# Decoder block on eight cores: gate slices block by block, slot scores head by head, and two tokens' latent sums joined to the last pair

## Chip, cores, metric

The kernel runs on the 8 cores of one Trainium2 chip, each with a TensorE (matrix products), a VectorE, a ScalarE, a GpSimd and DMA queues that SyncE and ScalarE fill. The cores exchange nothing. The metric is the device time of the slowest core in microseconds, the median of several executions.

## What is computed

One layer of a hybrid decoder on 1024 tokens of 1024 features, float32. Half of the mixing heads are retention heads, the other half latent attention (MLA): queries and keys meet in a latent space of 128 features, and the softmax's weights sum the latents, which a projection then turns into values. The parts that matter here:

```python
h = rms_norm(x, g_pre_mix)
z = h @ w_in                       # retention q, k, v, gate; MLA c_q, c_kv, k_pe
y_ret = silu(g_r) * group_norm(retention(q_r, k_r, v_r)) * g_ret_gn
y_mla = causal_softmax(q_m, k_m) @ v_m        # 8 heads, v_m = rms_norm(c_kv) @ w_ukv
mix = concat([y_ret, y_mla]) @ w_o
x = x + rms_norm(mix, g_post_mix)
h = rms_norm(x, g_pre_ffn)
u = causal_depthwise_conv(h @ w_up, conv_w, conv_b)     # width 3, 2 x 2816 columns
gate, up = split(u)
f = (gelu(gate) * up) @ w_down
x = x + rms_norm(f, g_post_ffn)
e = (p @ w_ple) * sigmoid(x @ w_ple_gate + b)
x = x + rms_norm(e, g_post_ple)
```

## The kernel before

Each core owns 128 tokens and computes keys, values and latents of all tokens up to its own. As the convolution of width 3 looks two tokens back, a core carries 130 columns (`OWN`): its own 128 and the two in front (`HALO`). Activations are held transposed, features on the partitions, as eight blocks of 128 features (`KD = 8`). Each engine has a program of its own, written out in order by hand; engines meet only through semaphores, and `wait_ge` holds everything behind it on that engine.

Weights come as units of 128 x 1024 floats through a ring of 15 slots that SyncE fills (`unit`, L603 to L606); a unit's DMA waits until the unit 15 places earlier has been used (`unit_done`, or `part_lo` for units that are split into parts). A float32 matmul is two TensorE instructions in the trace; an operand that is split into a high and a low fp32r part takes three products of one instruction each (`PASSES`).

**Retention.** `score_slots(pair)` (L1687) computes the scores of the last two key tiles for the two heads of a pair. The heads lie on partitions 0 to 63 and 64 to 127, so each matmul uses half of the array's rows; the loop goes over tiles outside and heads inside. Pair 0 waits for both halves of the padded queries (`pad_queries` on VectorE, L1270), later pairs for both masks of the pair before (`mask_sT`, L1231).

**Attention.** Eight heads of 128 own queries, and as a ninth round (`n = HEADS`) the 8 x 2 = 16 rows of the two tokens in front. Per round: `score`, softmax on ScalarE, GpSimd divides by the total, TensorE turns the weights (`turn_probs`, L1779), ScalarE copies the high part (L948; L950 for the ninth round, whole and in float32) and VectorE the low part (L1340). `attend(pair)` (L1794) sums the latents for two heads at once: 8 tiles x 3 products of 256 columns in PSUM bank 6, which `copy_av` (L955) brings to `o_lat`. `attend_halo` (L1802) does the same for the 16 rows with 8 float32 matmuls of 16 columns, in the same bank, so behind `copy_av(PAIRS - 1)`; L958 copies it. The value projection (`uv`, L1857) waits for all five copies. Its results go to `mix` by ScalarE (L986) and VectorE (L1367), and the output projection's MLA half waits for those (`y_mla`).

The output projection's retention half (`add_retained`, L1812) is laid between these steps as filling: at the end of attention the order is `turn_probs(HEADS)`, `attend(3)`, blocks 3 and 4 of the second half, `attend_halo`, block 5, value projection, blocks 6 and 7, main part (64 instructions).

**Residual and first feed-forward slices.** Squares of `mix` on ScalarE, their sum over partitions by a matmul with ones, the norm on VectorE. TensorE meanwhile does the `w_ple` product (L1883) and `keep_warm(X1_WAIT)`, four 128x128 matmuls of ones (L1615). The residual `x1` is formed block by block on VectorE and GpSimd; ScalarE multiplies by the gain into `h_own` (L998), and each of the eight blocks is released (`x1_gained`). The projection of gate slice 0 (`project`, L1609) waits for each block; then follow up slice 0, the transposes of `x1` (`turn_x1`, L1892), gate slice 1, the sum of squares of `x1` (`sum_added`, L1601; its input is VectorE's L1182), up slice 1, gate and up slices 2 and 3, and the first down product (`down(0)`, L1905). Behind the sum: ScalarE's logarithm and exponential (L829, L831), VectorE's norm, ScalarE's copies of the turned `x1` and a load of the Gelu table, then for each slice norm (L1411), convolution (L1023, L1424), Gelu, and the split of the down weights (ScalarE L1014 high, VectorE L1415 low). `down(j)` waits for that split. Each further slice is gate, up and down, `DOWN_LAG = 3` behind.

**End.** After the last down product TensorE adds the bias and does `keep_warm(F_WAIT)`, two matmuls of ones, while the residual `x2` is formed (L1469); then it turns `x2` (L1934) and multiplies it with `w_ple_gate` (L1938).

Of the kernel before, what the change touches and what calls it, by code (L numbers as in the profile page):

```python
# [19 lines left out]
P = 128  # L20
# [18 lines left out]
X1_WAIT = 4  # L39
F_WAIT = 2  # L40
# [35 lines left out]

F32 = mybir.dt.float32
# [19 lines left out]
for _j in range(FF_TILES + DOWN_LAG):  # L97
    if _j < FF_TILES:
        FF_ORDER += [("gate", _j), ("up", _j)]
    if _j >= DOWN_LAG:  # L100
        FF_ORDER.append(("down", _j - DOWN_LAG))
# [137 lines left out]
def place(nc, ctx, io):  # L239
# [55 lines left out]
    room = 26624  # L295
# [64 lines left out]
    m.prob_T = [late(f"probs_T{i}", 2 * SEQ, F32R).rearrange("p (t z n) -> p t z n", t=TILES, z=2) for i in range(2)]  # L360
    m.halo_T = late("halo_probs_T", TILES * HEADS * HALO).rearrange("p (t n) -> p t n", t=TILES)
# [125 lines left out]
    s.pT_halo = sem("pT_halo")  # L487
# [276 lines left out]
def scalar_program(act, m):  # L764
# [175 lines left out]
    def copy_probs(n):  # L940
# [4 lines left out]
        for c in range(2):  # L945
# [3 lines left out]
            else:  # L949
                act.activation(m.halo_T[:, tiles, :], src[:, :, 0:HEADS * HALO], ACT.Copy).then_inc(s.pT_halo, 1)  # L950

    def copy_av(pair):
        act.wait_ge(s.av_done, pair + 1)
        if pair < PAIRS:
            act.activation(m.o_lat[:, 2 * pair:2 * pair + 2, HALO:OWN], ps[:, 6, 0:2 * P].rearrange("p (z n) -> p z n", z=2), ACT.Identity,  # L955
                           scale=gain).then_inc(s.av_copied, 1)
        else:
            act.activation(m.o_lat[:, :, 0:HALO], ps[:, 6, 0:HEADS * HALO].rearrange("p (h n) -> p h n", h=HEADS), ACT.Identity,  # L958
# [24 lines left out]
    copy_av(PAIRS)  # L983
# [91 lines left out]
def vector_program(dve, m):  # L1075
# [260 lines left out]
    def copy_probs(n):  # L1336
        for c in range(2):
            src, tiles = ps[:, 4 + c, :].rearrange("p (t n) -> p t n", t=4), slice(4 * c, 4 * c + 4)
            dve.wait_ge(s.pT_hi, 2 * n + c + 1)
            dve.tensor_tensor(m.prob_T[1][:, tiles, n % 2, :], src, m.prob_T[0][:, tiles, n % 2, :].bitcast(F32), ALU.subtract).then_inc(s.pT_lo, 1)  # L1340
# [6 lines left out]
    for n in range(HEADS + 2):  # L1347
# [12 lines left out]
        if 0 <= n - 2 < HEADS:  # L1360
            copy_probs(n - 2)
# [147 lines left out]
def tensor_program(pe, m):  # L1509
# [93 lines left out]
    def project(u, out, acts, blocks=None):  # L1603

        w = take(u).rearrange("p (k c) -> p k c", k=KD)
        for k in range(KD):
            if blocks:
                pe.wait_ge(blocks, k + 1)
# [69 lines left out]
    def score_slots(pair):  # L1678

        if pair == 0:  # L1680
            pe.wait_ge(s.q_ready, 2)
        else:

            pe.wait_ge(s.sT_ready, 2 * pair)
        for tile in range(2):
            for z, (rows, _) in enumerate(head_halves(pair)):
# [96 lines left out]
    def attend(pair):  # L1783

        pe.wait_ge(s.pT_lo, 4 * pair + 4)
# [10 lines left out]
        last.then_inc(s.av_done, 1)  # L1796

    def attend_halo():
# [290 lines left out]
```

## Time and profile before

| | |
|---|---|
| median of 3 runs | 353.61 us (353.03 to 353.74) |
| profiled execution | 352.93 us |
| its span, slowest core (core 3) | 351.4 us |
| spans of all cores | 348.9 to 351.4 us |
| TensorE busy (matmuls) | 339.4 us, 97% |
| VectorE, ScalarE, GpSimd busy | 61%, 45%, 19% |
| DMA read | 67.92 MB, 195 GB/s over the span |

All times in the rows are microseconds from the start of the core's span. The profiled execution took 352.93 us, 1.5 more than the longest span, and lies 0.7 under the median. A line `L1609` is a line of the kernel; PE is TensorE's matmuls, PEld its weight loads, which run ahead of them. The chain of waits is followed back from the last instruction, so what stands in it decided the end.

### The profile page before, as it was taken

Reading aid. Unit: us, or ns where it says so; the run is one execution under the profiler, and the core shown is the slowest. Engines: PE = TensorE matmul, PEld = TensorE weight load, DVE = VectorE, ACT = ScalarE, POOL = GpSimd, SP = SyncE. Lnnn points to the kernel's source line nnn. Section 1 sums busy time; section 2 is a strip of 40 time slices with the busy share of each in tenths; the row PEclk is TensorE's granted clock in tenths of the full one; section 3 lists DMA queues with packets and bytes.
Section 4 is the critical chain, followed back from the end, with each engine's and each line's share of the span. In section 5 each row is a group of like instructions: output and inputs, shape, how many; then the busy total and the mean of one; then the engine's idle time right before and its main releaser. Section 6 shows DMA issues by size and latency. Waiting matters only on the chain.

```text
span 351.4 us, 7410 instructions; the slowest of 8 cores (348.9 to 351.4 us)
## 1 busy us (share of the span) xinstructions
PE 339.4 (97%) x2414; PEld 309.7 (88%) x2414; DVE 216.0 (61%) x474; ACT 157.3 (45%) x328; POOL 68.2 (19%) x105
## 2 busy tenths in 40 slices
PE   6999999999999999999999999999999999999892
PEld 6899889899899999978879997999999999999692
DVE  0699894447313245875658035488876766786864
ACT  3565822423402233853565115455544434464653
POOL 2232675516324170022212000000000000000003
PEclk9899999999999999999999999999999999999898
DMA  6998699332000099980000069999999999995001
GB/s 160 298 336 300 182 323 337 120 119 99 25 0 0 9 292 332 335 309 2 0 4 2 0 214 291 354 278 315 320 330 315 328 313 314 315 323 188 2 1 60
DMA packets 20057, 68.92 MB, mean 196 GB/s; under 512 B 2226, under 2 KB 3634, under 8 KB 20020
## 3 DMA queue, kind: packets, MB, share of 16 engines
q1 hardware_dynamic: 19444, 67.58, 59.7%
q10 hardware_dynamic: 576, 0.87, 0.9%
q8 instruction: 20, 0.33, 0.4%
q14 instruction: 17, 0.14, 0.2%
HBM read 67.92 MB, written 0.52 MB: 195 GB/s over the span
## 4 chain that ended last, share of the span: by engine, by line
PE 83%; issue 5%; DVE 5%; DMA 3%; ACT 2%; SPq 1%; DVEq 0%; POOLq 0%; POOL 0%; ACTq 0%
PE banks L1609 27%; PE banks L1526 22%; PE banks L1905 9%; PE banks L1812 4%; PE banks L1794 3%; PE banks L1938 3%; DMA w_raw<-in_w_kvl 3%; PE banks L1767 3%; PE banks L1779 2%; PE banks L1583 1%; PE banks L1761 1%; PE banks L1883 1%; PE banks L1687 1%; PE banks L1667 1%; DVE rope_cos L1119 1%
## 5 line engine op out<-in xcount | busy, mean ns | idle before, releaser
L1609 PEld LDWEIGHTS banks<-h_own,unit_slot 128*128 128x128 f32 x864 | 100.8, 190 | 2.2 <-issue 0.5
L1609 PE MATMUL banks<-h_own,unit_slot 128*128 128x130 f32 x864 | 101.9, 275 | 0.2
L1526 PE MATMUL banks<-w_kvl,x_part 128*128 128x336 f32 (+1 forms) x504 | 94.1, 346 | 1.6 <-ACT w_kvl L771 1.5
L1526 PEld LDWEIGHTS banks<-w_kvl,x_part 128*128 128x128 f32 x504 | 84.1, 190 | 10.3 <-issue 2.5
L1023 ACT ACTIVATE conv_acc<-up_normed,gains 128x128 f32<-128x128 f32 x44 | 19.3, 487 | 27.3 <-DVE up_normed L1411 27.2
L1905 PE MATMUL banks<-part,ffn_inner 128*128 128x512 f32 x88 | 27.8, 405 | 0.0
L1424 DVE SCALAR_TENSOR_TENSOR conv_acc<-up_normed,gains,conv_acc 128x128 f32<-128x128 f32 x88 | 25.1, 346 | 1.4 <-ACT conv_acc L1023 1.4
L1141 DVE SCALAR_TENSOR_TENSOR rope_products<-banks,rstd_x,rope_cos 128x512 f32<-128x512 f32 x8 | 6.0, 750 | 31.8 <-PE banks L1526 31.4
L802 ACT ACTIVATE lat_raw<-banks,rstd_x 128x160 f32<-128x160 f32 x8 | 3.1, 393 | 48.3 <-PE banks L1526 48.3
L753 POOL TENSOR_TENSOR rstd_row<-total_row,neghalf 128x1 f32<-128x1 f32 x2 | 1.1, 552 | 113.1 <-DVE total_row L1458 113.1
L1082 DVE SCALAR_TENSOR_TENSOR w_kvl<-w_raw,w_kvl 128x592 fp32r<-128x592 f32 x16 | 14.6, 926 | 11.8 <-ACT w_kvl L771 11.8
L744 POOL TENSOR_SCALAR probs<-probs,inverse 128x1024 f32<-128x1024 f32 (+1 forms) x9 | 10.0, 1117 | 52.8 <-DVE inverse L1334 52.8
L1014 ACT ACTIVATE part<-unit_slot 128x1024 fp32r<-128x1024 f32 x18 | 18.6, 1043 | 0.0
L1905 PEld LDWEIGHTS banks<-part,ffn_inner 128*128 128x128 f32 x88 | 15.9, 188 | 2.7
L1030 ACT ACTIVATE gelu<-conv_acc 128x128 f32<-128x128 f32 x22 | 6.8, 310 | 22.5 <-DVE conv_acc L1424 22.5
L1905 PE MATMUL banks<-part_rows,ffn_inner 128*128 128x512 f32 x44 | 16.1, 407 | 0.0
L1415 DVE TENSOR_TENSOR part<-unit_slot,part 128x1024 fp32r<-128x1024 f32 x13 | 15.8, 1217 | 0.0
L1340 DVE TENSOR_TENSOR probs_T<-banks,probs_T 128x512 fp32r<-128x512 f32 x16 | 10.3, 684 | 9.0 <-ACT probs_T L948 9.0
L1411 DVE TENSOR_TENSOR up_normed<-banks,norm_own 128x260 f32<-128x260 f32 x22 | 9.4, 426 | 10.4 <-PE banks L1609 10.2
L1812 PE MATMUL banks<-mix,unit_slot 128*128 128x130 f32 x128 | 15.3, 276 | 0.0
L1812 PEld LDWEIGHTS banks<-mix,unit_slot 128*128 128x128 f32 x128 | 14.7, 190 | 0.2 <-issue 0.2
L1415 DVE TENSOR_TENSOR part<-unit_slot,part_rows 128x1024 fp32r<-128x1024 f32 x12 | 14.5, 1216 | 0.1
(235 smaller groups left out, 554.0 us busy)
## 6 DMA issues: line engine op xcount, KB each, us to landing
unit_slot<-in_units SPq DMA_DIRECT2D x98, 512.0 KB, 7.1
w_raw<-in_w_kvl SPq DMA_DIRECT2D x7, 596.0 KB, 12.4
x_row<-in_x_rows SPq DMA_DIRECT2D x8, 512.0 KB, 7.5
x_raw<-in_x_turned SPq DMA_DIRECT2D x6, 512.0 KB, 6.2
row_gains<-in_row_gains SPq DMA_DIRECT2D x2, 512.0 KB
mask_raw<-in_masks SPq DMA_DIRECT2D x1, 640.0 KB, 6.9
consts<-in_consts SPq DMA_DIRECT2D x1, 582.0 KB, 10.1
x_own<-in_x_own SPq DMA_DIRECT2D x1, 520.0 KB, 9.9
```

The lines of the kernel that those rows point to most:

```text
L1014: act.activation(m.parts[0][i % PARTS], m.slots[u % RING], ACT.Copy).then_inc(s.part_hi, 1)
L1023: act.activation(m.acc[:, j % 2, i, :], m.up[:, j % 2, i, HALO:OWN], ACT.Identity, scale=m.gains[:, C_TAP2 + c:C_TAP2 + c + 1], bias=m.gai ...
L1082: dve.scalar_tensor_tensor(m.w[1][:, k, cols], m.w_raw[:, k, cols], m.w_in[:, k, 0:1], m.w[0][:, k, cols].bitcast(F32), ALU.mult, ALU.subt ...
L1415: dve.tensor_tensor(m.parts[1][i % PARTS], m.slots[MOVING[i] % RING], m.parts[0][i % PARTS].bitcast(F32), ALU.subtract).then_inc(s.part_lo, 1)
L1424: return dve.scalar_tensor_tensor(acc, z[:, i, HALO - back:OWN - back], m.gains[:, tap + c:tap + c + 1], acc, ALU.mult, ALU.add)
L1526: last = pe.matmul(out, m.x[xi][t][:, k, :], m.w[wi][:, k, a:b], start=(k == 0 and xi + wi == 0), stop=(k == KD - 1 and (xi, wi) == end))
L1609: last = pe.matmul(out, w[:, k, :], acts[:, k, :], start=(k == 0), stop=(k == KD - 1))
L1767: last = pe.matmul(out, lat[a], m.lat_T[b][:, cols], start=False, stop=(a == 1))
L1794: last = pe.matmul(ps[:, 6, 0:2 * P], m.lat_parts[a][:, t, :], m.prob_T[b][:, t, :, :], start=(t == 0 and a + b == 0), stop=(t == TILES - ...
L1812: return pe.matmul(ps[:, MIX_BANKS[b // 2], (b % 2) * OWN:(b % 2 + 1) * OWN], w[:, k * P:(k + 1) * P], m.mix[:, k, :], start=(k == 0 and b ...
L1905: last = pe.matmul(ps[:, 4 + c, :], m.f[a][:, j % F_SLOTS, :], column_half(m.parts[b][j % PARTS], c), start=(j == 0 and a + b == 0), stop= ...
L1938: return pe.matmul(gate_bank(ps, q), m.x2_T[a][:, k, :], column_block(m.parts[b][(FF_TILES + k) % PARTS], q), start=False, stop=(k == KD - ...
```

## The change

- Gate slices 0 and 1 are the first two units of the feed-forward part and are multiplied together by a new `project_two`: for each block of `h_own`, gate 0 and then gate 1. Then up 0, the transposes of `x1`, up 1, the sum of squares. `project` loses its wait for blocks.
- `X1_WAIT` goes from 4 to 0, `F_WAIT` from 2 to 4.
- `score_slots` loops over heads outside and tiles inside, and each head waits for its own half of the queries or its own mask.
- The turned weights of the 16 rows get a high and a low part (ScalarE and VectorE) and lie behind the 256 columns of the pair in one array (`all_T`, 272 columns a tile, `WIDE`). The last `attend` multiplies 272 columns; `attend_halo` is gone. It waits for the 16 rows' parts too. `copy_av(3)` makes two copies.
- The filling blocks move: 3 to 5 ahead of `attend(3)`, 6 and 7 between it and the value projection, none behind the value projection.
- The room for the late arrays grows from 26624 to 26688 floats.

```diff
-X1_WAIT = 4
-F_WAIT = 2
+X1_WAIT = 0
+F_WAIT = 4
+WIDE = 2 * P + HEADS * HALO
 for _j in range(FF_TILES + DOWN_LAG):
-    if _j < FF_TILES:
+    if _j < 2:
+        FF_ORDER += [(("gate", "up")[_j], 0), (("gate", "up")[_j], 1)]
+    elif _j < FF_TILES:
         FF_ORDER += [("gate", _j), ("up", _j)]
@@ arrays
-    m.prob_T = [late(f"probs_T{i}", 2 * SEQ, F32R).rearrange("p (t z n) -> p t z n", t=TILES, z=2) for i in range(2)]
-    m.halo_T = late("halo_probs_T", TILES * HEADS * HALO).rearrange("p (t n) -> p t n", t=TILES)
+    m.all_T = [late(f"probs_T{i}", TILES * WIDE, F32R).rearrange("p (t n) -> p t n", t=TILES) for i in range(2)]
+    m.prob_T = [part[:, :, 0:2 * P].rearrange("p t (z n) -> p t z n", z=2) for part in m.all_T]
+    m.halo_T = [part[:, :, 2 * P:WIDE] for part in m.all_T]
@@ scalar_program
-                act.activation(m.halo_T[:, tiles, :], src[:, :, 0:HEADS * HALO], ACT.Copy).then_inc(s.pT_halo, 1)
+                act.activation(m.halo_T[0][:, tiles, :], src[:, :, 0:HEADS * HALO], ACT.Copy).then_inc(s.pT_hi, 1)
     def copy_av(pair):
         act.wait_ge(s.av_done, pair + 1)
-        if pair < PAIRS:
-            act.activation(m.o_lat[:, 2 * pair:2 * pair + 2, HALO:OWN], ps[:, 6, 0:2 * P].rearrange("p (z n) -> p z n", z=2), ACT.Identity,
-                           scale=gain).then_inc(s.av_copied, 1)
-        else:
-            act.activation(m.o_lat[:, :, 0:HALO], ps[:, 6, 0:HEADS * HALO].rearrange("p (h n) -> p h n", h=HEADS), ACT.Identity,
+        act.activation(m.o_lat[:, 2 * pair:2 * pair + 2, HALO:OWN], ps[:, 6, 0:2 * P].rearrange("p (z n) -> p z n", z=2), ACT.Identity,
+                       scale=gain).then_inc(s.av_copied, 1)
+        if pair == PAIRS - 1:
+            act.activation(m.o_lat[:, :, 0:HALO], ps[:, 6, 2 * P:WIDE].rearrange("p (h n) -> p h n", h=HEADS), ACT.Identity,
                            scale=gain).then_inc(s.av_copied, 1)
@@ vector_program, copy_probs
+            if n < HEADS:
+                dve.tensor_tensor(m.prob_T[1][:, tiles, n % 2, :], src, m.prob_T[0][:, tiles, n % 2, :].bitcast(F32),
+                                  ALU.subtract).then_inc(s.pT_lo, 1)
+            else:
+                dve.tensor_tensor(m.halo_T[1][:, tiles, :], src[:, :, 0:HEADS * HALO], m.halo_T[0][:, tiles, :].bitcast(F32),
+                                  ALU.subtract).then_inc(s.pT_lo, 1)
@@ tensor_program, score_slots
-        if pair == 0:
-            pe.wait_ge(s.q_ready, 2)
-        else:
-            pe.wait_ge(s.sT_ready, 2 * pair)
-        for tile in range(2):
-            for z, (rows, _) in enumerate(head_halves(pair)):
+        for z, (rows, _) in enumerate(head_halves(pair)):
+            if pair == 0:
+                pe.wait_ge(s.q_ready, z + 1)
+            else:
+                pe.wait_ge(s.sT_ready, 2 * pair - 1 + z)
+            for tile in range(2):
                 last = pe.matmul(ps[:, SCORE_BANKS[z], tile * OWN:(tile + 1) * OWN], m.k_T[rows, tile, pair * P:(pair + 1) * P],
                                  m.q_pad[rows, pair, z, :], start=True, stop=True)
@@ attend
-        pe.wait_ge(s.pT_lo, 4 * pair + 4)
+        width = WIDE if pair == PAIRS - 1 else 2 * P
+        pe.wait_ge(s.pT_lo, 4 * pair + 4 + (2 if pair == PAIRS - 1 else 0))
-                last = pe.matmul(ps[:, 6, 0:2 * P], m.lat_parts[a][:, t, :], m.prob_T[b][:, t, :, :], start=(t == 0 and a + b == 0),
+                last = pe.matmul(ps[:, 6, 0:width], m.lat_parts[a][:, t, :], m.all_T[b][:, t, 0:width], start=(t == 0 and a + b == 0),
                                  stop=(t == TILES - 1 and a == 1))
-    def attend_halo():
-        ...
@@ order
     turn_probs(HEADS)
+    add_retained(1, range(3, 6))
     attend(PAIRS - 1)
-    add_retained(1, range(3, 5))
-    attend_halo()
-    add_retained(1, range(5, 6))
+    add_retained(1, range(6, KD))
     (value projection)
-    add_retained(1, range(6, KD))
@@ feed-forward
+    def project_two(u, outs):
+        ws = [take(u + n).rearrange("p (k c) -> p k c", k=KD) for n in range(2)]
+        for k in range(KD):
+            pe.wait_ge(s.x1_gained, k + 1)
+            for w, out in zip(ws, outs):
+                last = pe.matmul(out, w[:, k, :], m.h_own[:, k, :], start=(k == 0), stop=(k == KD - 1))
+                if k == KD - 1:
+                    last.then_inc(s.unit_done, 1)
+    project_two(U_FF, (ps[:, 0, 0:OWN], ps[:, 1, 0:OWN]))
-    for i, (kind, j) in enumerate(FF_ORDER):
+    for i, (kind, j) in enumerate(FF_ORDER[2:], 2):
...
-        if (kind, j) == ("gate", 1):
+        if (kind, j) == ("up", 1):
             sum_added(s.x1_added, s.x1_sum)
```

## Rows read from the trace of the kernel before

**Rows 1.** Spans and mean granted clock of the cores.
```profile
core 0: 348.9 us, clock 0.995
...
core 3: 351.4 us, clock 0.986
```

**Rows 2.** The page: busy time, share of the span and instructions of each engine.
```profile
PE 339.4 (97%) x2414; PEld 309.7 (88%) x2414; DVE 216.0 (61%) x474; ACT 157.3 (45%) x328; POOL 68.2 (19%) x105
```

**Rows 3.** Waits of SyncE's DMA queue: us in total, times, longest.
```profile
SPq L603 <- PE banks L1609: 86.9, 49, 3.2
```

**Rows 4.** Chain of waits, then TensorE's timeline, end of attention: start, length, what.
```profile
194.79 3.04 PE banks L1794 x24
...
198.73 1.75 PE banks L1802 x16
...
201.03 1.08 PE banks L1857 x16
...
202.04 8.13 PEld L1812 LDWEIGHTS banks<-mix,unit_slot 128*128 128x128 f32 x72 [0.17 <-issue]
```

**Rows 5.** Timeline of ScalarE and VectorE, same stretch; brackets: idle before.
```profile
194.89 0.34 ACT L950 ACTIVATE halo_probs_T<-banks 128x64 f32<-128x64 f32 x2 [2.64 <-PE banks L1779]
197.93 0.48 ACT L955 ACTIVATE o_lat<-banks,gains 128x256 f32<-128x256 f32 x1 [2.70 <-PE banks L1794]
200.58 0.28 ACT L958 ACTIVATE o_lat<-banks,gains 128x16 f32<-128x16 f32 x1 [2.17 <-PE banks L1802]
...
202.22 0.29 DVE L1367 COPY mix<-banks 128x130 f32<-128x130 f32 x1 [0.15 <-PE banks L1857]
```

**Rows 6.** Timeline of the first feed-forward slices.
```profile
216.01 2.11 ACT L998 ACTIVATE h_own<-x,gains 128x130 f32<-128x130 f32 x6 [0.53 <-DVE x L1397]
216.53 0.30 PEld L1609 LDWEIGHTS banks<-h_own,unit_slot 128*128 128x128 f32 x2 [0.26 <-issue]
219.47 2.05 DVE L1182 TENSOR_REDUCE root_own<-squares 128x130 f32<-128x1040 f32 x1 [2.14 <-ACT squares L1001]
220.25 0.91 PEld L1892 LDWEIGHTS banks<-consts,x 128*128 128x128 f32 x8
222.91 0.30 PEld L1601 LDWEIGHTS banks<-root_own,ones 128*128 128x128 f32 x2
```

**Rows 7.** Timeline from the sum of squares to the first two down products.
```profile
223.50 0.37 ACT L829 ACTIVATE root_own<-banks,eps 128x130 f32<-128x130 f32 x1 [4.14 <-PE banks L1601]
...
230.31 1.22 DVE L1415 TENSOR_TENSOR part_rows<-unit_slot,part 128x1024 fp32r<-128x1024 f32 x1
...
232.09 0.19 PEld L1905 LDWEIGHTS banks<-part,ffn_inner 128*128 128x128 f32 x1
...
234.10 1.22 DVE L1415 TENSOR_TENSOR part<-unit_slot,part 128x1024 fp32r<-128x1024 f32 x1
...
237.06 1.23 PEld L1905 LDWEIGHTS banks<-part,ffn_inner 128*128 128x128 f32 x6
```

**Rows 8.** Timeline: queries and slot scores; below, eight full-height matmuls of ones.
```profile
149.42 0.70 DVE L1270 TENSOR_TENSOR q_pad<-q_cos,consts 64x520 f32<-64x520 f32 x1
150.27 0.72 PE L1687 MATMUL banks<-q_pad,k_T 64*128 64x130 f32 x8 [0.23 <-DVE q_pad L1270]
...
214.96 1.05 PE L1615 MATMUL banks<-ones 128*128 128x128 f32 x8
```

**Rows 9.** 331 to 333 us of cores 0, 3 (PEclk third from last); last matmuls.
```profile
331.00:333.00 2.00, 2.00 (x19) 2.00 (x19) 2.00 (x4) 1.19 (x2) 0.00 (x0) 1.00 0.03 8
331.00:333.00 2.00, 1.93 (x9) 1.96 (x10) 1.97 (x4) 2.00 (x3) 0.00 (x0) 0.51 0.04 8
330.04 3.08 PE L1938 MATMUL banks<-part,x_T 128*128 128x256 f32 x24 [0.23 <-ACT x_T L1051]
330.04 0.81 PE L1934 MATMUL banks<-consts,x 128*128 128x128 f32 x4 [0.91 <-DVE x L1469]
331.07 4.59 PE L1938 MATMUL banks<-part,x_T 128*128 128x256 f32 x24 [0.23 <-ACT x_T L1051]
```

More of the change, by code:

```diff
@@ L293, in place @@
     x_second = turned("x_second", 0, D_MODEL, F32).rearrange("p (k n) -> p k n", k=KD)
-    room = 26624
+    room = 26688
     held = (RING - BASE_SLOTS + KEPT_ROWS) * UNIT
@@ L486, in place @@
     s.pT_lo = sem("pT_lo")
-    s.pT_halo = sem("pT_halo")
     s.lat_part_hi = sem("lat_part_hi")
@@ L982, in scalar_program @@
     copy_av(PAIRS - 1)
-    copy_av(PAIRS)
     for pair in range(0, PAIRS, 2):
@@ L1339, in copy_probs @@
             dve.wait_ge(s.pT_hi, 2 * n + c + 1)
-            dve.tensor_tensor(m.prob_T[1][:, tiles, n % 2, :], src, m.prob_T[0][:, tiles, n % 2, :].bitcast(F32), ALU.subtract).then_inc(s.pT_lo, 1)
+            if n < HEADS:
[4 more added lines that the diff above has]
+                                  ALU.subtract).then_inc(s.pT_lo, 1)
     first = {3: [lambda: mask_sT(2)]}
@@ L1346, in vector_program @@
             7: [refine_o, lambda: gate_o(0)], 8: [lambda: gate_o(1)]}
-    for n in range(HEADS + 2):
+    for n in range(HEADS + 3):
         if n == 1:
@@ L1359, in vector_program @@
             step()
-        if 0 <= n - 2 < HEADS:
+        if 0 <= n - 2 <= HEADS:
             copy_probs(n - 2)
@@ L1601, in sum_added, with project @@
         pe.matmul(ps[:, 7, 0:OWN], m.ones, m.root, start=True, stop=True).then_inc(done, 1)
-    def project(u, out, acts, blocks=None):
+    def project(u, out, acts):
         w = take(u).rearrange("p (k c) -> p k c", k=KD)
         for k in range(KD):
-            if blocks:
-                pe.wait_ge(blocks, k + 1)
             last = pe.matmul(out, w[:, k, :], acts[:, k, :], start=(k == 0), stop=(k == KD - 1))
@@ L1793, in attend @@
             for a, b in PASSES:
-                last = pe.matmul(ps[:, 6, 0:2 * P], m.lat_parts[a][:, t, :], m.prob_T[b][:, t, :, :], start=(t == 0 and a + b == 0),
+                last = pe.matmul(ps[:, 6, 0:width], m.lat_parts[a][:, t, :], m.all_T[b][:, t, 0:width], start=(t == 0 and a + b == 0),
                                  stop=(t == TILES - 1 and a == 1))
-        last.then_inc(s.av_done, 1)
-    def attend_halo():
-        pe.wait_ge(s.pT_halo, 2)
-        pe.wait_ge(s.av_copied, PAIRS)
-        for t in range(TILES):
-            last = pe.matmul(ps[:, 6, 0:HEADS * HALO], m.lat[:, t, :], m.halo_T[:, t, :], start=(t == 0), stop=(t == TILES - 1))
         last.then_inc(s.av_done, 1)
@@ L1921, in tensor_program @@
                 pe.wait_ge(s.mean_ready, 4)
-            project(U_FF + i, ps[:, (0, 1, 6, 7)[j % 4], z * OWN:(z + 1) * OWN], m.h_own, s.x1_gained if i == 0 else None)
+            project(U_FF + i, ps[:, (0, 1, 6, 7)[j % 4], z * OWN:(z + 1) * OWN], m.h_own)
         if (kind, j) == ("up", 0):
             turn_x1()
-        if (kind, j) == ("gate", 1):
+        if (kind, j) == ("up", 1):
             sum_added(s.x1_added, s.x1_sum)
```

## The prediction

> **What bounds the kernel now.** I read the spans of the cores first, then the busy times, then the chain of waits, then the timeline of each stretch that the change touches. The eight cores run the same program; the slowest takes 351.4 us, core 0 348.9 [rows 1]. TensorE is busy with matmuls for 97% of the span, VectorE for 61%, ScalarE for 45% [rows 2], so behind the first stage nearly every piece of the chain is one of TensorE, and a microsecond is won only where TensorE does less or waits less. The weights are no limit: the queue that loads them waits 86.9 us in all for TensorE to give slots back [rows 3]. All five edits are therefore judged by when TensorE can issue its next instruction. One float32 matmul is two TensorE instructions, and 72 weight loads in a row take 8.13 us [rows 4], so an instruction of 128 or 130 columns costs 0.113 us, one 128-feature block 0.225 us and a projection of eight blocks 1.80 us.
>
> **Latent sums of the two tokens in front.** Removed: the separate pass of 16 instructions, 1.75 us, on the path [rows 4]. Added: each of the 24 instructions of the last pair's sum is 16 columns wider (272 for 256). The sum of 24 takes 3.04 us, 0.127 us each for 256 columns [rows 4]; in proportion that is 24 x 0.127 x 16/256 = 0.19 us, and I take 0.17, since part of each is fixed; bounds 0 and 0.19. The last pair's sum now waits for the last turned weights and their low part: ScalarE's two copies run from 194.89 for 0.34 us [rows 5], and VectorE's two new subtractions of 128x64 can't take longer than the 0.29 us of its 128x130 copy each [rows 5], so all is there by 195.9. TensorE meanwhile multiplies three blocks of the output projection (12 instructions, 1.35 us, from 194.79 to 196.14). They hide it with some 0.2 us to spare; without that cover it would cost up to 1.1 us.
> The sum then starts 1.35 us later than now. ScalarE's copy of it began 3.14 us after the start (197.93 against 194.79) [rows 4, 5]; plus 0.17 gives 199.45. Two copies follow each other (0.48 and 0.28 us [rows 5], less 0.1 of overlap), and end at 200.11. Now the small copy ends at 200.86 and the value projection starts at 201.03 [rows 4, 5], so it starts at 200.28, 0.75 us earlier. TensorE's own work (3.04 + 0.17 + 8 instructions of 0.90) would let it start at 200.25: the two remaining blocks cover the copies almost exactly.
> The price comes behind it. Now eight instructions of the output projection follow the value projection (of the 72 that begin at 202.04, the main 64 begin at 202.94), and they hide VectorE's last copy (202.22 to 202.51) [rows 4, 5]. In the new order nothing does: the main part starts when that copy is released, 202.51 + 0.12 - 0.75 = 201.88 (0.12 for a release: in rows 8 the first score matmul starts 0.15 behind the queries, and weight loads go a little ahead). TensorE stands idle for nearly half a microsecond there, but does the 64 instructions from 201.88 instead of 202.94. **Gain 1.06 us**, bounds 0.9 and 1.3. Squares, norm and residual behind it start from TensorE's ends and move by the same amount.
>
> **First two gate slices block by block.** ScalarE releases the blocks of the normed rows: six activations from 216.01 for 2.11 us, and the weight load of the third block goes at 216.53, 0.52 after its activation began [rows 6]. Now the first gate slice follows that pace, then the first up slice runs freely and ends at 220.25, when the transposes begin [rows 6]. With two slices per block a block costs 0.45 us, more than the 0.35 of ScalarE (2.11 for six): from the third block, 216.53 + 6 x 0.45 = 219.23. Two projections are done at 219.23 instead of 220.25, 1.02 us earlier; taking away four matmuls of ones ahead of it costs nothing, as they only filled this wait.
> But the step that everything waits for next is the sum of squares of these rows. Its input is ready at 221.52 and it now goes at 222.91, 2.66 us behind the start of the transposes, with them and one gate slice between [rows 6]. In the new order it stands behind the first up slice, the transposes and the second up slice: 219.23 + 1.79 + 2.66 = 223.68, that is **0.77 us later**. From it hangs a chain without a gap: ScalarE's logarithm at 223.50, norm, convolution, and VectorE's split of the first down weights, from 230.31 for 1.22 us, so to 231.53; the first down product starts at 232.09, only 0.56 later, and TensorE came to it without waiting [rows 7]. Moved by 0.77 the split ends at 232.30, and the down product starts 0.12 behind it, at 232.42. Now there are 9.18 us from the sum to the down product, with five slices; with four it is 7.38, so TensorE arrives at 231.06 and waits 1.35 us. So this part saves TensorE 1.02 us and gives it all back: **0.33 us lost**, bounds 0.1 and 0.6. It is lost once: VectorE's splits are 3.79 us apart while the down products are 4.97 apart [rows 7], so from the second slice on TensorE sets the pace again.
>
> **Slot scores head by head.** The same eight instructions in another order, and the first head's half needs one mask or one half of the queries less. Eight half-height instructions take 0.72 us, eight full-height ones 1.05 [rows 8]. The latter are seven steps of 0.113 and the length of one, 0.26; so the former are four steps and that length, two instructions a step: the two heads, in separate halves of the array, overlap. The second half of the queries is ready at 150.12 and the scores start right behind [rows 8]; the second head's four instructions must still run after that, and they are half of a stretch in which both run at once. I take 0; bounds 0.4 gained (the first head's share done early at the two calls that wait for VectorE) and 0.7 lost (below).
>
> **Matmuls of ones at the end.** Two more, 4 x 0.113 = 0.45 us, fall into a wait of 0.91 us for VectorE [rows 9]: free. They bear on the clock. In cores 1 to 7 (core 3 stands for them in the rows) the granted clock is at its lower level, 0.50 or 0.51 (1.2 GHz), from 331 to 333 us, after a stretch in which TensorE mostly waited; core 0 keeps 1.00 (2.4 GHz) [rows 9], and its 24 products take 3.08 us instead of 4.59, 1.51 less [rows 9]. More filling spares some cores, but the time is that of the slowest, and seven of eight fell; I expect about half to fall still. That takes the maximum over fewer cores: 0.15 us gained; bounds 0 and 1.6.
>
> **The sum.** -1.06 + 0.33 + 0 - 0.15 = -0.9 us. On the profiled execution (352.93 us, span 351.4) that is 352.0; the median of the runs stands 0.7 above it, so 353.61 - 0.9 = **352.7 us**.
>
> **The rivals.**
> A, the heads in strict order: if TensorE lets the second head's matmuls start only behind all of the first's, the overlap goes. Speaking for it: nothing in the trace has four of one half in a row. Against: a full overlap, two a step from the first to the last, which suits two halves that run on independently. Price: 3 more steps of 0.113 in the two calls where no head waits, 0.7 us: 353.4. The Trainium skill ("TensorE: Matmul & The Clock Gate", Part 3, The mechanism) states that matmuls of different row groups overlap but start and end strictly in program order; by that rule this rival would hold, and no row here shows the new order.
> B, the clock is kept on all cores by the longer filling: 1.5 us more than the forecast, 351.3. For it: core 0 with its full clock. Against: the fill closes less than half of the waits.
> C, the 1.02 us of the gate slices is kept, because a step between the sum and the first split has slack that I don't see: -1.06 - 1.02 - 0.15 = -2.2, 351.4. Against: the rows of that chain follow each other.
> D, the attention gain is lost: a copy is late or the wider matmul falls to another rate, and the wait behind the value projection grows. Near no change, 353.6.
> E, the other side, slower: the new 1.35 us wait ahead of the first down product makes the clock fall there, as the waits at the end do. That halves the rate of TensorE-bound work for a spell like the one in rows 9, whose 24 products grew by 1.51 us and some more behind them; 1.7 us, so 354.4. It decides only if the 1.35 us alone brings the lower level; at the end there are 0.91 us of waiting in one piece and more pieces around it, with little full-rate work between.
>
> **How the numbers follow.** Forecast 0.52 (its own range 352.3 to 353.2), A 0.12, B 0.10, C 0.08, D 0.08, E 0.07, rest 0.03. The range must reach B and C below and A and D above: 351.2 to 353.8, which leaves out E and the rest. A measurement tells about 0.2%, 0.7 us, from no change. Faster by more: B, C and seven tenths of the forecast, with a little of the rest, 0.57; within: A, D and the other part, 0.35; slower 0.08.
>
> **What would show it.** In the changed profile: no pass of 16 between 198 and 200; the value projection 0.75 us earlier, an idle piece of 0.4 us behind it, the main part 1.06 earlier. The two gate slices ending together 1.0 us earlier (less the shift), the sum of squares 0.8 us later against the residual than now, and TensorE idle for 1.3 us ahead of the first down product, released by VectorE's split. The eight score instructions still in 0.7 us. The lower clock near 330 us in some cores and not in others. The forecast is wrong if TensorE doesn't wait ahead of the first down product, if that wait is 2 us or more, or if no core falls at the end.

## The result: 1.3 us faster, and the profile after

The changed kernel takes **351.91 us** (median of 10 runs) beside 353.34 us of the kernel before, timed on the same chip (10 runs). The ratio is 0.9962, 95% interval 0.9952 to 0.9972, so 1.34 us or 0.4% faster (1.0 to 1.7 us). Runs that were slow because some cores had a lower granted clock than the others (one of these ten, 368.37 us with cores 4 and 5 at 0.93 and 0.92) are left out of the ratio, here and below. The forecast was 0.9 us faster, 352.7 us. Its sign and its outer range (351.2 to 353.8 us) held; the range that it gave the forecast itself (352.3 to 353.2) was missed by 0.4 us. Two of its terms did not hold, and a condition that the prediction set for itself failed: it called itself wrong "if no core falls at the end", and none fell.

Page of the changed kernel, first group: busy time of each engine [before: rows 2]. Then spans and granted clock of the cores [before: rows 1].

```profile
PE 336.6 (96%) x2394; PEld 306.2 (87%) x2394; DVE 216.1 (62%) x476; ACT 157.0 (45%) x328; POOL 67.8 (19%) x105
```
```profile
core 0: 349.1 us, clock 0.990
...
core 3: 351.3 us, clock 0.990
core 4: 348.3 us, clock 0.996
```

TensorE has 20 matmul instructions fewer. The span of the slowest core is the same as before (351.3 for 351.4), but that is the draw of one execution: this core's first stage, which the change doesn't touch, took 1.5 us longer than before. The median of the eight cores fell from 350.9 to 349.3. To see the change I therefore set stages against each other, from the start of one TensorE instruction to the start of another: of each kind the first, of the last turn of the weights its last, of the sum of squares its second. They agree between the cores within a few hundredths of a microsecond, except the last one. Worked out from the TensorE records of all cores (us, median of eight; e1 to e4 are the runs below):

```
stage (from TensorE instruction to instruction)   before  after   e1     e2     e3     e4
rotary scores -> first slot scores                 4.42   4.12   4.40   4.12   4.40   4.41
first slot scores -> last turn of the weights     44.31  44.58  44.31  44.59  44.30  44.35
last turn -> w_ple product                        16.93  16.00  16.93  16.01  16.93  16.00
w_ple product -> sum of squares of x1             11.62  12.37  11.62  12.37  12.37  11.62
sum of squares of x1 -> first down product         8.98   8.75   8.98   8.75   8.75   8.98
first down product -> bias (the down stage)       95.25  95.25  95.25  95.26  95.26  95.25
first to last w_ple_gate product, upper clock     11.92  12.27  11.93  12.28  11.92  12.29
  cores at the upper clock throughout                 1      8      8      2      3      5
  the same stretch, cores that fell, longest      13.43     -      -   13.81  13.45  13.80
```

Chain of waits of the changed kernel at the end of attention: start, length, what [before: rows 4].

```profile
196.30 1.54 PE banks L1811 x12
197.84 3.00 PE banks L1800 x24
200.84 0.89 PE banks L1811 x8
201.73 1.11 PE banks L1855 x16
202.84 0.04 issue
202.89 0.02 DVEq L1373
202.91 0.04 issue
202.95 0.30 DVE mix L1374
203.25 0.25 issue
203.50 0.57 PE banks L1811 x3
```

The pass of 16 is gone. Twelve instructions of the output projection stand ahead of the last pair's sum (L1800), eight behind it, and then the value projection (L1855). TensorE does nothing between 202.84 and 203.50: it waits for VectorE's last copy, which ends at 203.25, and its next matmul starts 0.25 us behind it (0.30 is the median of the cores).

Timeline of the first feed-forward slices, changed kernel; in brackets the idle time before and who ended it [before: rows 6, 7].

```profile
217.06 2.76 PEld L1915 LDWEIGHTS banks<-h_own,unit_slot 128*128 128x128 f32 x24 [0.25 <-issue]
...
219.74 1.87 PEld L1614 LDWEIGHTS banks<-h_own,unit_slot 128*128 128x128 f32 x16
220.01 2.06 DVE L1184 TENSOR_REDUCE root_own<-squares 128x130 f32<-128x1040 f32 x1 [2.14 <-ACT squares L1003]
221.53 0.91 PEld L1888 LDWEIGHTS banks<-consts,x 128*128 128x128 f32 x8
...
224.20 0.30 PEld L1608 LDWEIGHTS banks<-root_own,ones 128*128 128x128 f32 x2
...
231.59 1.22 DVE L1422 TENSOR_TENSOR part_rows<-unit_slot,part 128x1024 fp32r<-128x1024 f32 x1
...
233.14 0.19 PEld L1901 LDWEIGHTS banks<-part,ffn_inner 128*128 128x128 f32 x1 [1.47 <-issue]
233.17 0.47 PE L1901 MATMUL banks<-part,ffn_inner 128*128 128x512 f32 x1 [1.31 <-DVE part_rows L1422]
```

This is the new wait. The two gate slices (L1915) run at one instruction per 0.115 us from the third block on and free TensorE early, but the sum of squares (L1608) starts at 224.20 although its input is there at 222.07. The split of the first down weights (L1422) ends at 232.81, and TensorE has stood idle for 1.31 us when the first down product starts. The clock doesn't react; the third column from the end is the granted clock (windows of core 3):

```profile
231.00:233.00 2.00, 0.86 (x8) 0.66 (x6) 1.96 (x5) 1.03 (x3) 0.00 (x0) 1.00 1.10 365
233.00:235.00 2.00, 1.83 (x10) 1.59 (x11) 1.51 (x7) 1.26 (x2) 0.00 (x0) 1.00 0.93 283
```

The calls of the slot scores in the changed kernel (timeline of TensorE; the first head's half may start before the second's is ready) [before: rows 8]:

```profile
151.51 0.97 PE L1692 MATMUL banks<-q_pad,k_T 64*128 64x130 f32 x8
...
154.58 0.72 PE L1692 MATMUL banks<-q_pad,k_T 64*128 64x130 f32 x8
...
158.24 0.72 PE L1692 MATMUL banks<-q_pad,k_T 64*128 64x130 f32 x8
...
159.92 0.88 PE L1692 MATMUL banks<-q_pad,k_T 64*128 64x130 f32 x8
```

Where no head waits, eight instructions take 0.72 us in either order. The first and the last call start early and then wait for the second head.

End of the changed kernel, core 3: TensorE's timeline and a window with the granted clock [before: rows 9].

```profile
331.10 0.81 PE L1941 MATMUL banks<-consts,x 128*128 128x128 f32 x4 [0.46 <-DVE x L1476]
332.13 3.08 PE L1945 MATMUL banks<-part,x_T 128*128 128x256 f32 x24 [0.23 <-ACT x_T L1053]
```
```profile
333.00:335.00 2.00, 2.00 (x19) 2.00 (x18) 2.00 (x4) 1.28 (x2) 0.00 (x0) 1.00 0.03 8
```

The wait for VectorE is 0.46 us long where it was 0.91, the granted clock stays 1.00, and the 24 products take 3.08 us where this core took 4.59.

### The profile page after: what moved, and what is told of

It is laid out like the page before. It is cut to its first block, busy times and chain, and to the rows that moved or that the text cites. A ratio compares the mean times of both kernels' runs of the same rounds, so it can differ in the third digit from the quotient of the medians.

```text
span 351.3 us, 7374 instructions; the slowest of 8 cores (348.3 to 351.3 us)
## 1 busy us (share of the span) xinstructions
PE 336.6 (96%) x2394; PEld 306.2 (87%) x2394; DVE 216.1 (62%) x476; ACT 157.0 (45%) x328; POOL 67.8 (19%) x105
## 4 chain that ended last, share of the span: by engine, by line
PE 81%; DMA 5%; DVE 4%; issue 3%; ACT 3%; SPq 2%; DVEq 0%; POOLq 0%; POOL 0%; ACTq 0%
PE banks L1614 25%; PE banks L1533 22%; PE banks L1901 9%; DMA w_raw<-in_w_kvl 5%; PE banks L1811 4%; PE banks L1800 3%; PE banks L1772 3%; PE banks L1945 3%; PE banks L1784 2%; PE banks L1915 1%; PE banks L1766 1%; PE banks L1590 1%; SPq L613 1%; SPq L619 1%; PE banks L1672 1%
## 5 line engine op out<-in xcount | busy, mean ns | idle before, releaser
L1614 PEld LDWEIGHTS banks<-h_own,unit_slot 128*128 128x128 f32 x832 | 96.8, 191 | 1.7
L1614 PE MATMUL banks<-h_own,unit_slot 128*128 128x130 f32 x832 | 97.6, 275 | 0.0
L1422 DVE TENSOR_TENSOR part<-unit_slot,part 128x1024 fp32r<-128x1024 f32 x13 | 15.8, 1218 | 0.2 <-issue 0.2
L1422 DVE TENSOR_TENSOR part<-unit_slot,part_rows 128x1024 fp32r<-128x1024 f32 x12 | 14.5, 1217 | 0.1
## 6 DMA issues: line engine op xcount, KB each, us to landing
w_raw<-in_w_kvl SPq DMA_DIRECT2D x7, 596.0 KB, 13.5
```

What stands on the lines that cost most here:

```text
L1422: dve.tensor_tensor(m.parts[1][i % PARTS], m.slots[MOVING[i] % RING], m.parts[0][i % PARTS].bitcast(F32), ALU.subtract).then_inc(s.part_lo, 1)
L1614: last = pe.matmul(out, w[:, k, :], acts[:, k, :], start=(k == 0), stop=(k == KD - 1))
```

## The experiments

Each is one edit of the kernel before or of the changed kernel. Line numbers differ by a few between kernels, so I name the work with them. Where a gain is given, it is what the ratio makes of the median of before.

**e1, the two matmuls of ones alone.** Kernel before with

```diff
-F_WAIT = 2
+F_WAIT = 4
```

> The kernel before with one edit of the change: F_WAIT 4 for 2, two more matmuls of ones (four instructions, 0.45 us) in the waits of the convolution's last down slice. In the changed kernel no core shows the lower granted clock at the end, and from the first to the last of its 24 last gate products it takes 12.27 us from the transposes' gate sum on every core, where cores 1 to 7 of the kernel before took 12.85 to 13.43. Theory T (the two matmuls keep the clock): this kernel too stays at the upper clock at the end on all eight cores, and the stretch is 11.9 to 12.3 us; the time is 0.6 to 1.4 us below the kernel before. Rival F (my forecast: about half of the cores still fall, and what the changed kernel shows is luck or comes from its other edits): some cores fall, the slowest sets the time, 0 to 0.3 us below. If the stretch is 12.27 us and not the 11.92 of core 0 before, the filling itself has a price of 0.35 us; if it is 11.92, the 0.35 comes from elsewhere.

Measured: 352.67 beside 353.39 us, ratio 0.9970 (0.9959 to 0.9982): 1.06 us faster (0.6 to 1.5). All eight cores stay at the upper clock, and the stretch is 11.90 to 11.94 us. Theory T holds. Chain of core 3: the 24 products take 3.09 us, where cores that fell took 4.59 [rows 9].

```profile
329.63 3.09 PE banks L1938 x24
```

This one line is most of the gain of the whole change. The filling itself costs nothing: 11.93 us agrees with core 0 of before, 11.92.

**e2, the change without the two matmuls.** Changed kernel with

```diff
-F_WAIT = 4
+F_WAIT = 2
```

> The changed kernel with F_WAIT back at 2; all else of the change stays. Theory T: most cores fall to the lower clock at the end again, the stretch from the first to the last gate product is 12.9 to 13.5 us on the slowest, and the time is 0.6 to 1.3 us above the changed kernel, some 0.4 to 0.7 below the kernel before. Rival F: the fall at the end depends on the work ahead of it (the earlier stages moved), so the cores stay at the upper clock without the two matmuls, and the time is within 0.3 us of the changed kernel.

Measured: 353.08 us, ratio to before 0.9988 (0.9979 to 0.9997): 0.42 us faster, so 0.9 less than with them. Six cores fall. Core 5, chain and window 331 to 333 us (granted clock 0.59, 1.00 in e1 and in the changed kernel):

```profile
331.05 4.61 PE banks L1945 x24
```
```profile
331.00:333.00 2.00, 1.95 (x10) 1.98 (x11) 1.99 (x4) 2.00 (x3) 0.00 (x0) 0.59 0.03 8
```

Theory T again; the longest stretch is 13.81 and not 13.5, by the 0.35 us that e4 explains. Together with e1 this settles the term: the filling is worth about 1 us in either kernel, and nothing else of the change keeps the clock.

**e3, the gate slices alone.** Kernel before with

```diff
-X1_WAIT = 4
+X1_WAIT = 0
...
+    project_two(U_FF, (ps[:, 0, 0:OWN], ps[:, 1, 0:OWN]))
+    for i, (kind, j) in enumerate(FF_ORDER[2:], 2):
...
-        if (kind, j) == ("gate", 1):
+        if (kind, j) == ("up", 1):
             sum_added(s.x1_added, s.x1_sum)
```

> The kernel before with only the gate slices changed: first gate slice and second gate slice block by block, the order gate 0, gate 1, up 0, up 1, no matmuls of ones ahead of them, the sum of squares behind the second up slice; F_WAIT 2. My theory, from the changed kernel's stages (0.75 later to the sum, 0.23 back in what follows): 0.5 us slower than the kernel before, with TensorE waiting 1.3 us for VectorE's split ahead of the first down product. The forecast said 0.33 slower. Rival C (the 1.02 us saved are kept): 1.0 faster. Rival E (the wait of 1.3 us brings the lower clock at the down products): 1.7 slower.

Measured: 354.15 us, ratio 1.0016 (1.0002 to 1.0030): 0.57 us slower. The stages say 0.75 later to the sum and 0.23 back, 0.52 in all. The waits of TensorE (engine and line, for whom: us, times, longest):

```profile
PE banks L1907 <- DVE part_rows L1417: 1.3, 1, 1.3
PE banks L1947 <- DVE x L1471: 0.9, 1, 0.9
```

The wait ahead of the down product is there without the rest of the change. Rivals C and E fall.

**e4, the latent ride alone.** Changed kernel with heads, gate slices and both fillings as before; what is left is `width = WIDE` in the last `attend`, `halo_T` as part of `all_T`, and the blocks of the output projection moved ahead.

> The kernel before with only the latent sums of the two tokens in front riding with the last pair: no pass of 16 of their own, 272 columns for 256 in the last sum of 24, all eight blocks of the output projection ahead of the value projection. Theory: from the last turn of the weights to the next projection 0.93 us less, as in the changed kernel (16.93 to 16.00), and the time 0.9 below the kernel before; the forecast said 1.06. Rival D (a copy is late and the wait behind the value projection takes it): 0.3 or less.

Measured: 352.68 us, ratio 0.9977 (0.9966 to 0.9987): 0.81 us faster. Its stage is 0.93 shorter, as expected. What I hadn't expected is the last column of the table: at the upper clock the gate products take 12.29 us, not 11.92. The ride costs 0.35 us 130 us behind the place where it stands. The place is VectorE's third subtraction of the turned residual. By timeline, first e1, then e4, both at the upper clock; the bracket is VectorE's idle time.

```profile
333.52 0.42 DVE L1474 TENSOR_TENSOR x_T<-banks,x_T 128x256 fp32r<-128x256 f32 x1 [0.51 <-ACT x_T L1051]
```
```profile
333.62 0.42 DVE L1479 TENSOR_TENSOR x_T<-banks,x_T 128x256 fp32r<-128x256 f32 x1 [0.88 <-ACT x_T L1051]
```

The splits behind it come later by the 0.37 us. In the records of all cores the wait ends, and the subtraction starts 0.41 us behind the end of the wait's record in e4 and 0.04 behind it in e1 (the expectations below put this at 0.42 and 0.06). Was it the place in VectorE's stream or the place in memory, which the ride moved too? That is e7 and e8.

The chip of e5 to e8 and that of e9 to e12 granted a clock of 0.81 for long stretches in every kernel, the kernel before included (382.99 and 373.14 us), and the changed kernel did not run on either. So I take no difference of times from these runs, only stages on cores whose granted clock was 1.00 there.

**e5, the heads alone.** Kernel before with

```diff
-        if pair == 0:
-            pe.wait_ge(s.q_ready, 2)
-        else:
-            pe.wait_ge(s.sT_ready, 2 * pair)
-        for tile in range(2):
-            for z, (rows, _) in enumerate(head_halves(pair)):
+        for z, (rows, _) in enumerate(head_halves(pair)):
+            if pair == 0:
+                pe.wait_ge(s.q_ready, z + 1)
+            else:
+                pe.wait_ge(s.sT_ready, 2 * pair - 1 + z)
+            for tile in range(2):
```

> The kernel before with only the slot scores head by head. Theory: in the changed kernel the first call starts 0.30 us earlier behind the rotary scores (4.12 for 4.42) and the last turn of the weights comes 0.27 later behind it (44.58 for 44.31), so the edit moves nothing: here the same two intervals, 0.03 in their sum, and the time within 0.3 us of the kernel before (with some cores at the lower clock at the end, as before). Rival A (strict order: the two heads no longer overlap): 0.7 us slower, with the eight instructions taking 0.9 us or more where no head waits.

Measured (381.9 beside 382.99 us): on cores 0 and 1, at full clock there, 4.12 and 44.52 or 44.55 us: the sum is 48.64 or 48.67 for 48.73. The call itself, core 0:

```profile
151.85 0.72 PE L1687 MATMUL banks<-q_pad,k_T 64*128 64x130 f32 x8
...
155.51 0.72 PE L1687 MATMUL banks<-q_pad,k_T 64*128 64x130 f32 x8
```

The start 0.30 us earlier is given back before the last turn. Cores 2 and 3, also at full clock in this stretch but just out of a spell at 0.81, give 48.45 and 48.43 us; the same two cores give 48.47 and 48.48 in e7, which has the old order, so this isn't the edit's doing. Rival A falls.

**e7, four waits in VectorE's stream.** Kernel before with, in an idle time behind the attention,

```diff
+    for _ in range(4):
+        dve.wait_ge(s.pT_hi, 1)
```

> The kernel before with four repeats of an already satisfied wait in VectorE's stream, in an idle time behind the attention; nothing is computed otherwise. In the runs with the latent ride (which has four more instructions of VectorE, two waits and two subtractions) VectorE starts the third subtraction of the turned second residual 0.42 us after its wait has ended, on every core, where the kernels without it show 0.06; with it the stretch of the gate products at the upper clock is 12.28 us and not 11.92. Theory P (it is the place of the instruction in VectorE's stream): the four repeats alone bring the 0.42, and 12.28 on cores at the upper clock. Rival M (it is the place of the data in memory, which the ride moved): 0.06 and 11.92 here. The time: 0 to 0.4 slower than the kernel before by P, the same by M.

Measured (381.88 beside 382.99 us): the four waits, which compute nothing and move no data, bring the late start on all eight cores. Core 1 was at full clock at the end:

```profile
346.08 0.42 DVE L1476 TENSOR_TENSOR x_T<-banks,x_T 128x256 fp32r<-128x256 f32 x1 [0.86 <-ACT x_T L1051]
```

Its gate stretch is 12.28 us. Theory P is shown, rival M falls.

**e8, two waits in the changed kernel.** The same lines with `range(2)`.

> The changed kernel with two repeats of an already satisfied wait in VectorE's stream behind the attention, in an idle time of the engine. Theory P (the place of the instruction in VectorE's stream sets the late start of the third subtraction): moved by two, the late start falls on another instruction that has work queued ahead of it, the 0.42 is 0.06, the gate stretch 11.92 for 12.27 us and the time 0.35 us below the changed kernel. Rival M (place of the data): nothing changes.

Measured (380.09 beside 382.99 us): the late start is gone on all cores (core 1 below), and the stretch is 11.93 to 11.94 on cores 0 to 3. Of the eight cores none fell to the lower level.

```profile
343.51 0.42 DVE L1483 TENSOR_TENSOR x_T<-banks,x_T 128x256 fp32r<-128x256 f32 x1 [0.52 <-ACT x_T L1053]
```

**e12, e8 once more** on another chip.

> The same kernel as e8_after_two_waits (the changed kernel with two repeats of a satisfied wait in VectorE's stream), whose chip held the clock at 0.81 for long stretches. There the late start of the third subtraction was gone on all cores and the gate stretch took 11.93 us at the upper clock. Expected: the same here, the down stage unchanged at 95.25 us, and 0.35 us below the changed kernel.

Measured (371.33 beside 373.14 us): 11.93 or 11.94 on the six cores that were at full clock there, and no late start. Whether the down stage stayed at 95.25 us this chip can't say, as it lay at 0.81.

**e6 and e9, the sum of squares earlier.** Changed kernel with

```diff
             turn_x1()
-        if (kind, j) == ("up", 1):
             sum_added(s.x1_added, s.x1_sum)
```

> The changed kernel with the sum of squares of the residual taken ahead of the second up slice (directly behind the transposes) where the change has it behind. The sum then runs 1.79 us earlier against the gate slices. My reading: the chain from the sum to VectorE's split moves ahead by that much, TensorE comes to the first down product at 1.31 us before the present start and finds the split ready, so the wait of 1.31 us is gone and the stretch from the last attention projection to the first down product is 19.8 us for 21.12. The time is 1.2 to 1.4 us below the changed kernel. Rival C (the sum doesn't set the first split: something else of that chain does): no more than 0.3 below. Rival G (the sum's input, ready only when VectorE's squares are added, comes later than the sum's new place, and TensorE waits for it ahead of the second up slice): the wait takes back up to 0.5, and 0.8 are won.

> The same kernel as e6_sum_earlier (the changed kernel with the sum of squares ahead of the second up slice), whose chip held the clock at 0.81 for long stretches in every kernel. On its core 0, at full clock up to the first down product, the sum came 10.57 us behind the last attention projection (12.37 in the changed kernel) and the first down product 8.99 behind the sum: 19.56 for 21.12, 1.56 less, as the two waits that stood alone behind the released split (0.11 each) are hidden again too. Expected: 19.6 us on all cores, no idle time ahead of the first down product, and 1.3 to 1.6 us below the changed kernel's 351.9.

Measured on core 0 of e6, granted clock 1.00 from 214 to 229 us (timeline):

```profile
218.94 0.91 PEld L1888 LDWEIGHTS banks<-consts,x 128*128 128x128 f32 x8
...
219.82 0.30 PEld L1608 LDWEIGHTS banks<-root_own,ones 128*128 128x128 f32 x2
...
227.21 1.22 DVE L1422 TENSOR_TENSOR part_rows<-unit_slot,part 128x1024 fp32r<-128x1024 f32 x1
...
229.00 0.19 PEld L1901 LDWEIGHTS banks<-part,ffn_inner 128*128 128x128 f32 x1
```

The sum follows the transposes without a gap (rival G falls), the split is done at 228.43, and TensorE comes to the first down product at 229.00 with no idle time. From the w_ple product to it: 19.56 us, for 21.12 in the changed kernel and 20.60 before. Core 3 of e6 and core 2 of e11, at the upper clock from one to the other too, give 19.57. So by these stages the 1.02 us that the block-by-block slices save are all kept once the sum is moved. In e9, cores 2 and 3 give 10.58 us to the sum and no wait either, and 19.7 to the down product, of which the last 0.8 us were at the clock of 0.81. But the times of these chips don't show it: e9 took 371.82 us, e10, which keeps the late sum, 371.18. The expected 1.2 to 1.6 us in time are therefore not shown, and what a chip at that clock does with time saved is not settled here.

**e10, the order of three waits.** Changed kernel, `down(j)`:

```diff
-        pe.wait_ge(s.part_lo, j + 1)
-        pe.wait_ge(s.f_hi, j + 1)
         if j == 0:
             pe.wait_ge(s.x1_rows, 2)
+        pe.wait_ge(s.f_hi, j + 1)
+        pe.wait_ge(s.part_lo, j + 1)
```

> The changed kernel with the three waits ahead of the first down product in another order: the one for VectorE's split last, the two that are long satisfied ahead of it. In the changed kernel the first down product starts 0.33 us behind the end of the split, where my forecast took 0.12; its records show the three waits passing one after the other, 0.107 us apart. Theory W (a satisfied wait costs TensorE 0.107 us where nothing is queued ahead of it): the product starts 0.12 us behind the split, the stretch from the sum to it is 8.54 us for 8.75, and the time 0.2 us below the changed kernel, which a comparison of times hardly shows. Rival V (the release by VectorE's long split is slow in itself): 0.33 and 8.75 stay.

Measured: 8.53 to 8.57 us on the eight cores, for 8.75 (time 371.18 beside 373.14). Core 1, at the upper clock there: the split ends at 234.27 and the product starts at 234.42, 0.15 behind, where the changed kernel took 0.36.

```profile
233.06 1.21 DVE L1422 TENSOR_TENSOR part_rows<-unit_slot,part 128x1024 fp32r<-128x1024 f32 x1
...
234.42 0.48 PE L1901 MATMUL banks<-part,ffn_inner 128*128 128x512 f32 x1 [0.86 <-DVE part_rows L1422]
```

Theory W is shown: two satisfied waits behind the decisive one cost 0.21 us together.

**e11, both improvements.** Changed kernel with e6's edit and e8's.

> The changed kernel with the sum of squares ahead of the second up slice and two repeats of a satisfied wait in VectorE's stream behind the attention. By the stages of e6 and e8 the two gains add: 1.5 us from the sum (19.6 us to the first down product), 0.35 from the third subtraction of the turned residual (11.93 us of gate products for 12.27). 1.7 to 1.9 below the changed kernel, about 350.1 us, if all cores keep the upper clock at the end. Against: with VectorE's stream moved by two, the late start falls on the product ahead of one low part of the activations in the down stage, where it is hidden; if it isn't, the down stage takes up to 0.4 more than its 95.25 us and half of the second gain is gone.

Measured: 370.71 us beside 373.14, the lowest of the four changed kernels of that chip (371.18 is next, too close to tell apart). The stages are as expected: 10.58 us to the sum on cores 2 and 3, 11.92 to 11.94 of gate products on all cores, all at the upper clock. By stages this kernel is 1.5 + 0.35 us ahead of the changed one; that it beats it in time was not shown, as the two never ran on one chip.

## Why the prediction came out as it did

The parts add up. e1, e3 and e4 gave -1.06, +0.57 and -0.81 us, together -1.30, beside the -1.34 of the whole; the heads give nothing. Step by step:

- **Latent ride, forecast -1.06.** Its stage gave -0.93. The value projection came 0.79 us earlier against the last turn (0.75 forecast), and TensorE's idle time behind it, which the prediction placed, is there. The term that was mis-sized is the release behind the copy: from its end to the next weight load it is 0.27 us in the median of the cores (0.22 to 0.32) and not 0.12. In the records a second wait, for the weight slot, stands behind the one for the copy, 0.11 us later on core 3 and 0.15 on most others. And the prediction looked for no cost of the two added subtractions elsewhere: with their two waits they moved VectorE's later instructions by four places, which cost 0.35 us at the end. Net -0.58 by stages, -0.81 (-1.2 to -0.5) by the time of e4.
- **Gate slices, forecast +0.33.** +0.52 by stages, +0.57 by time. The sum went 0.75 us later (0.77), the split ended 8.61 us behind it as before, and TensorE waited 1.31 us (1.35). The one number that missed is again the release, 0.33 us to the weight load for 0.12, which e10 takes apart.
- **Heads, forecast 0.** -0.03. A blocked order of the two halves overlaps as fully as the alternating one: eight instructions take 0.72 us in both orders. In the first call of the changed kernel the second head's first matmul starts at 151.80, ahead of the last two of the first head's four (151.84 and 151.95; their weight loads tell them apart). The Trainium skill's rule that matmuls start and end strictly in program order ("TensorE: Matmul & The Clock Gate", Part 3, The mechanism) speaks for rival A; this trace doesn't agree with it.
- **Filling at the end, forecast -0.15. This step failed.** The prediction said "about half to fall still", since the filling leaves part of the waits open: 0.46 us of the 0.91 are still idle. No core fell, in the changed kernel or in e1: rival B, to which it gave 0.10. In the eight runs with `F_WAIT` at 4 none of 64 cores fell to the lower level there; in the six with 2, thirty of 48 did (seven before, then six, five, three, five and four of eight in e2, e3, e4, e5 and e7). Why half of a wait is enough, the runs don't say. The price of a fall was right: 1.51 us in the 24 products. On the time of the slowest core it came to 1.06 us; the likely reason, not tested, is that the cores' spans differ by 2.5 us for other causes and the slowest isn't always one that loses the full amount.
- **Rivals D and E.** Both fall: e4 keeps 0.81 us of the attention gain, and the clock stays 1.00 through the wait of 1.31 us.

So it was luck that the total came out within half a microsecond: errors of opposite sign met, about 0.9 us too little from the clock, against 0.13, 0.19 and 0.35 us of costs that I had too small or didn't have; the 0.2 us that these leave between their sum and the measured 1.34 lie within its interval. The forecast of 352.7 us stood on a median of 353.61 of three runs, which is 353.34 with ten, 0.27 lower; that is most of the rest of the 0.8 us to the measured 351.9. Rival B's 351.3 was 0.6 below the measured 351.9 for these same costs.

## What to carry to other kernels

When a step is made faster, look for the next step that everything waits for and see whether it moved: here the slices gained 1.0 us, the sum of squares behind them moved 0.75 later, and placing the sum one slice earlier keeps the gain, by the stages of e6. A few matmuls of ones in a wait can be worth more than a reworked stage, if the trace shows the granted clock falling there in some cores; test it alone, it is one number. Where TensorE stands idle for one of several waits, put that wait last: it was worth 0.21 us of a stage in e10.

## What the runs showed of the hardware that I had not expected

- **A satisfied wait costs TensorE 0.11 us when nothing is queued ahead of it.** In the changed kernel the three waits ahead of the first down product stand 0.111 and 0.106 us apart. Two of them behind the released one make 0.21 us (8.75 us to 8.53 to 8.57 in e10). Beside running matmuls they are hidden, as in the kernel before.
- **A fixed place in VectorE's stream starts late.** Counting VectorE's records in the trace, waits included, the instruction that is number 956 starts 0.40 to 0.42 us behind the end of its wait, for 0.04 to 0.05 elsewhere, on all eight cores, in each of the seven runs in which it is the third subtraction of the residual (the changed kernel, e2, e4, e6, e7, e9, e10); in the others that subtraction starts on time. Number 316 does so in every kernel, whatever is changed behind it. They are 640 apart, both follow a wait in which VectorE stood idle, and of the other instructions with 0.3 us or more of idle time and a wait ahead of them none starts so late. Where number 956 falls on an instruction with work ahead of it, no late start is seen. Four empty waits bring it (e7), two more move it away (e8, e12). The cause isn't known from these runs. The Trainium skill ("Runtime: NRT & Kernel Launch", Instruction fetch mechanics) says that instructions are streamed in blocks of 256 and that crossing a block's boundary is mostly hidden. 640 is two and a half such blocks, so by this count the two places aren't both such boundaries, and no run here shows what they are.
- **The kernel before has such a place on its path too.** Number 316 is the first half of the padded queries, in the chain of waits that leads to the first slot scores (chain, then timeline of VectorE, core 3). Moving it was not tried.

```profile
146.82 0.42 issue
```
```profile
147.23 0.69 DVE L1270 TENSOR_TENSOR q_pad<-q_cos,consts 64x520 f32<-64x520 f32 x1 [0.55 <-DVE q_cos L1264]
```
